# A two-layer hybrid block on one core: the opening loads reordered, low halves moved between engines, and a small transpose given another PSUM bank

## The diff under test

Six edits. (1) The loads of the positions and x are issued before weight piece 2, in place of behind it. (2) The low part of piece 3 goes from VectorE to GpSimd, and VectorE's place for it in the first norm is dropped. (3) ScalarE makes the high part of piece 3 before the squares of x, in place of behind them. (4) The transposes of the small columns claim bank 6 in the usual turn, in place of bank 3 outside it. (5) In the norms behind the mixer, VectorE prepares one piece ahead, in place of two, before the second half's scaling. (6) Before the first gate of the feed-forward block VectorE prepares two pieces ahead, in place of three.

```diff
         def vector_low(n):
...
-            return n in (0, 2, 3, HALVES + 4) or (part, i, b) in (("xv", 2, 0), ("xv", 2, 1), ("xv", 3, 0), ("xo", 3, 1))
+            return n in (0, 2, HALVES + 4) or (part, i, b) in (("xv", 2, 0), ("xv", 2, 1), ("xv", 3, 0), ("xo", 3, 1))
...
             for n in range(RAWS):
+                if n == 2:
+                    sp.dma_start(y_t[:, 0:S].bitcast(I32), pos_in.broadcast_to([P, S])).then_inc(pos_loaded, 16)
+                    sp.dma_start(x, x_in.rearrange("(c p) d -> p c d", p=P)).then_inc(x_loaded, 16)
                 sp.dma_start(raw[:, n, :], weights[n]).then_inc(raw_loaded[n], 16)
-                if n == 2:
-                    sp.dma_start(x, x_in.rearrange("(c p) d -> p c d", p=P)).then_inc(x_loaded, 16)
-                    sp.dma_start(y_t[:, 0:S].bitcast(I32), pos_in.broadcast_to([P, S])).then_inc(pos_loaded, 16)
...
-                def claim(what, reader, banks=range(7), turns=True):
+                def claim(what, reader, banks=range(7)):
                     b = min(banks, key=lambda b: ((b - turn[0]) % 8))
-                    if turns:
-                        turn[0] = (b + 1) % 8
+                    turn[0] = (b + 1) % 8
                     if b in last:
                         pe.wait_ge(*last[b][0].at(layer, last[b][1]))
...
-                o = claim("small_tok", (dve_gate, "x"), (3,), False)
+                o = claim("small_tok", (dve_gate, "x"), (6,))
                 pe.wait_ge(*act_copy.at(layer, "small"))
...
-            highs(act, done, HIGHS - 1)
+            highs(act, done, HIGHS)
...
                 if layer == 0:
-                    highs(act, done, HIGHS)
                     for j in range(4):
...
                 def prenorm(which, row, between=None):
                     dve.wait_ge(pre_loaded, 16 * (3 * layer + row + 1))
-                    if (layer, which) == (0, "mix"):
-                        low_parts(4)
...
                         for c in range(TILES):
                             scale_first(c)
-                        low_parts(ahead(product, 2))
+                        low_parts(ahead(product, 2 if part == "x" else 1))
...
                 for i in range(FF_SLOTS):
-                    low_parts(ahead(("gate", i), 2 if i else 3))
+                    low_parts(ahead(("gate", i), 2))
```

## What the kernel has to compute

```python
def reference(x, mem, positions, ...):
    for l in range(DEPTH):                      # DEPTH = 2
        h = _rms_norm(x, norm_mix_pre[l])
        y = _hybrid_mixer(h, positions, w_in[l], conv_w[l], a_log[l], dt_bias[l], gdn_norm[l], w_out[l], topk)
        x = x + _rms_norm(y, norm_mix_post[l])
        h = _rms_norm(x, norm_x_pre[l])
        mem_n = _rms_norm(mem, norm_mem[l])
        y = _memory_cross_attention(h, mem_n, w_xq[l], w_xkv[l], w_xo[l])
        x = x + _rms_norm(y, norm_x_post[l])
        h = _rms_norm(x, norm_ffn_pre[l])
        y = _swiglu(h, w_gu[l], w_down[l])
        x = x + _rms_norm(y, norm_ffn_post[l])
    return x
...
def _hybrid_mixer(h, positions, w_in, ...):
    proj = h @ w_in                             # split in a_q, a_k, a_v, i_q, i_k, i_w, b_qkv, b_a, b_b, g_a, g_b
    k = _rope(a_k.reshape(B, S, ATT_KV_HEADS, ATT_HEAD_DIM), positions)
    ki = _rope(i_k.reshape(B, S, 1, IDX_DIM), positions)[:, :, 0]
    wi = i_w * (IDX_HEADS ** -0.5)              # i_w, b_a, b_b and i_k are the "small" columns
    ...
```

## The kernel as it stood

| what | before |
| --- | --- |
| median of 3 runs | 1132.89 us (1132.62 to 1134.56) |
| the profiled execution: own time, span | 1134.56 us, 1132.8 us |
| TensorE busy | 1115.7 us, 98% |
| VectorE, ScalarE, GpSimd busy | 565.1, 567.0, 675.9 us |
| granted clock of TensorE, mean | 0.999 |
| TensorE's longest waits by line, total (times, longest) | L551 for xn 3.4 us (4, 1.3); L477 for the low part of h 1.7 us (2, 0.9); L477 for a low half 1.6 us (3, 0.6) |
| TensorE's share of the chain that ended last | 93% |

### Its profile

One profiled execution on the slowest core, in us unless ns is written; L12 is line 12 of the kernel. 1 busy time (PEld: TensorE's weight loads), 2 busy tenths in 40 slices (PEclk: granted clock), 3 DMA queues, 4 the chain that ended last, 5 costly groups with the idle time before them and its releaser, 6 DMA issues.

```text
span 1132.8 us, 19830 instructions
## 1 busy us (share of the span) xinstructions
PE 1115.7 (98%) x8108; PEld 1038.0 (92%) x8112; DVE 565.1 (50%) x1043; ACT 567.0 (50%) x894; POOL 675.9 (60%) x354
## 2 busy tenths in 40 slices
PE   8999999999999999999999999999999999999997
PEld 7999999998898899999899999999988979999996
DVE  6688558354513643534447856582635234212333
ACT  7546754334644544444464467543456545344443
POOL 4866767608673357644487758674297534576442
PEclk9999999999999999999999999999999999999999
DMA  7543444615543555555545434445155344555553
GB/s 283 172 146 133 166 126 170 172 37 184 188 164 122 179 172 186 185 185 184 184 156 170 154 134 151 141 163 149 57 193 197 112 167 152 186 185 184 186 186 112
DMA packets 63338, 183.41 MB, mean 162 GB/s; under 512 B 18576, under 2 KB 19088, under 8 KB 63248
## 3 DMA queue, kind: packets, MB, share of 16 engines
q1 hardware_dynamic: 47936, 172.51, 44.5%
q10 hardware_dynamic: 15312, 9.64, 3.1%
HBM read 179.51 MB, written 2.62 MB: 161 GB/s over the span
## 4 chain that ended last, share of the span: by engine, by line
PE 93%; DMA 3%; DVE 2%; ACT 1%; issue 1%; POOL 0%; DVEq 0%; POOLq 0%; ACTq 0%; SPq 0%
PE psum L477 26%; PE psum L478 26%; PE psum L479 26%; DMA sb_raw<-weights 2%; PE psum L614 1%; PE psum L905 1%; PE psum L884 1%; PE psum L658 1%; PE psum L641 1%; PE psum L790 1%; PE psum L797 1%; PE psum L625 1%; PE psum L751 1%; DVE sb_low L379 1%; PE psum L742 1%; PE psum L710 1%
## 5 line engine op out<-in xcount | busy, mean ns | idle before, releaser
L379 POOL TENSOR_TENSOR sb_low<-sb_raw,sb_high 128x1024 fp32r<-128x1024 f32 x260 | 625.9, 2419 | 340.7 <-ACT sb_high L369 329.3
L369 ACT ACTIVATE sb_high<-sb_raw 128x1024 fp32r<-128x1024 f32 x322 | 341.1, 1063 | 452.8 <-DMA sb_raw<-weights 399.1
L477 PE MATMUL psum<-sb_h_high,sb_high 128*128 128x256 f32 x1664 | 471.9, 284 | 2.2 <-DVE sb_h_low L1551 1.7
L479 PE MATMUL psum<-sb_h_high,sb_low 128*128 128x256 f32 x1664 | 469.6, 282 | 0.0
L478 PE MATMUL psum<-sb_h_low,sb_high 128*128 128x256 f32 x1664 | 469.3, 282 | 0.0
L477 PEld LDWEIGHTS psum<-sb_h_high,sb_high 128*128 128x128 f32 x1664 | 314.5, 189 | 5.2 <-DVE sb_h_low L1551 2.1
L478 PEld LDWEIGHTS psum<-sb_h_low,sb_high 128*128 128x128 f32 x1664 | 313.0, 188 | 0.8
L479 PEld LDWEIGHTS psum<-sb_h_high,sb_low 128*128 128x128 f32 x1664 | 312.6, 188 | 0.0
L379 DVE TENSOR_TENSOR sb_low<-sb_raw,sb_high 128x1024 fp32r<-128x1024 f32 x62 | 99.7, 1618 | 36.2 <-ACT sb_high L369 35.6
L1930 DVE SCALAR_TENSOR_TENSOR sb_sq<-sb_th,psum 128x512 f32<-128x512 f32 x22 | 15.1, 688 | 136.1 <-ACT sb_th L1362 136.1
L1701 DVE SCALAR_TENSOR_TENSOR sb_conv<-psum,sb_param,sb_conv 128x255 f32<-128x255 f32 (+1 forms) x144 | 58.3, 474 | 48.9 <-ACT sb_conv L1174 48.8
(11 more groups left out here) (278 smaller groups left out, 1579.0 us busy)
## 6 DMA issues: line engine op xcount, KB each, us to landing
sb_raw<-weights SPq DMA_DIRECT2D x322, 512.0 KB, 3.2
sb_pre_gain<-pre_gains ACTq DMA_DIRECT2D x6, 512.0 KB, 4.9
sb_post_gain<-post_gains ACTq DMA_DIRECT2D x6, 512.0 KB, 3.7
sb_kx<-mem SPq DMA_DIRECT2D x2, 512.0 KB, 4.6
sb_x<-x SPq DMA_DIRECT2D x1, 1024.0 KB, 10.8
t_dram<-sb_sq ACTq DMA_DIRECT2D x4, 256.0 KB, 2.9
out<-sb_x SPq DMA_DIRECT2D x4, 256.0 KB, 2.1
m_dram<-sb_m ACTq DMA_DIRECT2D x8, 64.0 KB, 2.0
```

The source lines that it names most:

```text
L369: nc.scalar.activation(high[:, n % HIGHS, :], raw[:, n % RAWS, :], ACT.Copy).then_inc(high_ready, 1)
L379: eng.tensor_tensor(low[:, k, :], raw[:, k, :], high[:, n % HIGHS, :].bitcast(F32), ALU.subtract).then_inc(low_ready[k], 1)
L477: pe.matmul(out, a[0], b[0], start=start, stop=False, **kw)
L479: return pe.matmul(out, a[1], b[0], start=False, stop=stop, **kw)
```

## Timing with the edit

Run time went up by 1.1%.

The changed kernel takes 1145.54 us (median; 1143.36 to 1146.69) against 1132.76 us for the kernel before beside it: a ratio of 1.0108, 95% interval 1.0095 to 1.0122, 12.8 us slower. In a later comparison it took 1146.98 us, a ratio of 1.0110 (1.0090 to 1.0130). The profiled execution took 1147.81 us, with a span of 1146.0 us and a mean granted clock of 0.993; the clocks of the other runs lie between 0.993 and 0.998. In the last experiment the profiled run was disturbed (1185.52 us, mean clock 0.882); it is left out of that kernel's median, and its trace is not used for TensorE's times.

What follows compares the result with a forecast made beforehand. TensorE, busy 1115.7 of 1132.8 us, was taken to bound the kernel. Small transposes 6.1, mix postnorm 0.6, first gate 0.4 and head 0.3 summed to 7.4 us slower: 1140.2 us, range 1138.3 to 1142.8.

Steps and rivals of the forecast that it cites:

- two waits at the small transposes: Small transposes, both layers: claiming bank 6 makes TensorE wait for VectorE's rotation of k; 6.1 us.
- low halves behind the mixer: Mix postnorm: the low half made ahead now starts with the row, done just when TensorE wants it; 0.3 us each layer.
- the first gate: First gate, layer 0 alone: its low half moves from 384.96 to behind the row at 388.97; 0.4 us.
- the head: Kernel opening: norm-dependent low halves start some 0.6 us later, existing idle hides most; 0.3 us.
- each layer therefore loses about 3.05 us: Small transposes: they wait from k's product to the end of k's rotation; 3.05 us a layer, 6.1 us together.
- let x arrive earlier: Head: x was to come earlier, with its squares behind two more high halves; part of the head's 0.3 us.
- two more high halves in front of the squares: Head: the squares of x now stand behind two more high halves; part of the head's 0.3 us.
- The way in which the forecast saw the kernel end not slower: Whole kernel: weight pipeline and VectorE run ahead, later waits vanish, head gains; 1132.5 us; chances 0.02 faster, 0.02 same.

Runs made afterwards that it cites:

- the last experiment: The changed kernel again (1146.98 us, 1.0110), beside the changed kernel with 13 unread matmuls before the claim of bank 6 (1143.67 us, 1.0092), both against the kernel before.

## Looking back

### Why the prediction was wrong

The forecast was 1140.2 us (1138.3 to 1142.8), slower by 7.4 us: 6.1 us for two waits at the small transposes, 0.6 us for low halves behind the mixer, 0.4 us at the first gate, 0.3 us at the head. Measured were 1145.5 us, 12.8 us slower. The direction and the main mechanism held; the sum stopped short.

**The main cause is the bank of the small transposes, and most of its price was foreseen.** Bank 6 had just been given to the product of k, so the transposes wait until VectorE has rotated k. The forecast took this from the code and the trace before and priced it at 3.05 us in each layer; TensorE's timeline afterwards shows 3.03 us twice. With bank 3 put back and all else as changed, the kernel took 1136.57 us, 1.0027 of before, in place of 1.0108: the bank is worth about 0.8%, 9 us of the 12.8. Bank 6 put alone into the kernel before cost 7.2 us (1141.08 against 1133.85 us; 1.0063, interval 1.0048 to 1.0078). The two halves measured apart, 0.63% and 0.27%, make less than the 1.08% measured together, but the intervals allow that they simply add.

**The step that failed is "each layer therefore loses about 3.05 us".** It took the wait to be the whole loss. Behind each stop the granted clock of TensorE stood at 0.50 (1.2 GHz) for some 6 to 7 us in the execution profiled, and the way from the transposes to the next logits took 14.58 and 14.50 us in place of 11.81 and 11.80: 2.77 and 2.70 us more. In the kernel before with bank 6 alone, 13 matmuls that nobody reads, put into each stop, kept the clock at 1.00, and that way took 11.82 and 11.81 us, although TensorE waited for the same rotation. So TensorE's standing still brings the low clock down on the work that follows. The Trainium skill, in "TensorE: Matmul & The Clock Gate" (Part 1: The HAM clock gate), says that the array's clock is passed at half rate or in full, according to how busy TensorE has been; the trace agrees, with 0.50 and 1.00 as the two levels around the stops.

In the kernel before, the longest stop after the start was 1.31 us, and no row there showed what 3 us would do. But the kernel held a sign of it that the forecast passed over: its `keep_busy` puts 12 and 2 matmuls that nobody reads in front of the transposes of the norm before the feed-forward block, where TensorE would otherwise wait for some 3.8 us. TensorE's rows before (some matmul records are missing):

```profile
372.04 2.54 PE L536 MATMUL psum<-sb_const_b 128*128 128x512 bf16 x11
375.88 1.32 PE L551 MATMUL psum<-sb_const,sb_region_a 128*128 128x128 f32 x8 [1.31 <-DVE sb_region_a L1541]
```

The granted clock stays at 1.00 there.

How much of the half clock remains at the end is less certain. The changed kernel with the stop filled took 1143.67 us against 1146.98 us without: 3.3 us by the medians, 2.0 us by the ratios to before, 1.0092 and 1.0110, whose intervals overlap. In the kernel before with bank 6 alone, filling the stop took off 1.2 us (1139.91 against 1141.08 us). The execution profiled, the slowest of its 21, shows more.

**The head was mis-sized: 0.3 us forecast, about 1.4 us measured.** The edits to the opening loads and to piece 3 alone made k's product 1.33 us late and the kernel 1.4 us slower (1.0016, interval 1.0004 to 1.0028). The trace before ends k's product later than other executions with the old head, 43.44 us against 42.28 and 42.21, so by traces the loss could be 2.5 us. The forecast let x arrive earlier. VectorE's instruction that waits for x started at 14.19 us before and at 14.46 after, although half a megabyte that had been loaded ahead of it now came behind it. The DMA view shows where the gain went. GB/s in 40 slices of the first 30 us, of the kernel before and then of the kernel with the head's edits alone:

```profile
GB/s 0 0 137 117 419 414 394 388 432 426 410 415 410 421 399 382 371 329 427 391 415 399 417 412 301 289 311 38 115 284 300 22 87 350 240 22 11 0 82 289
```

```profile
GB/s 0 0 115 128 398 426 395 422 410 426 324 60 209 407 431 431 421 415 410 421 426 410 381 395 399 421 404 208 5 104 344 251 0 153 366 180 0 0 0 0
```

From about 7.5 to 9.7 us the rate falls to 324, 60 and 209 GB/s; the same dip, to 59 to 67 GB/s, stands in all five traces with these loads reordered, and in none of the three with the old order. Against some 410 GB/s these three slices of 0.75 us are short of about 0.5 MB by estimate, as much as had been moved out of x's way. The load of the positions, 128 copies of one row, now stands ahead of x in the queue. That it causes the dip was not tried by itself. In the changed kernel weight piece 2 meanwhile landed later: ScalarE's rounding of it began at 15.45 us in place of 12.80, the squares of x behind it at 17.70 in place of 14.37, and the low halves that wait for the norm at 24.80 in place of 22.37, 2.4 us late and not 0.6. The forecast had put two more high halves in front of the squares; by the edit it is one, that of piece 3, as piece 2's stood there before too, and it is piece 2's late landing that counts. TensorE waited 0.64 and 1.57 us for low halves there and lost an older wait of 0.89, together 1.32.

**The low halves behind the mixer and at the gate were seen rightly in place, with sizes of the right order.** Behind the mixer 0.3 us a layer was forecast; TensorE waited 0.28 and 1.35 us in the execution profiled, 0.28 twice in the second profile of the same kernel. At the first gate 0.4 us was forecast and 1.32 and 0.69 us were measured in the two profiles, and 1.03 us with bank 3 put back. The low half did move behind VectorE's first step of the gate, which started at 396.94 us. In the trace before TensorE begins on that piece at 391.04 us, while the forecast itself had its low half done at 391 to 392, so the row would have carried up to 1 us.

**The way in which the forecast saw the kernel end not slower** was that stops let the weight stream run ahead so that later waits vanish. Some did: the trace after lacks waits of 0.42, 0.56, 0.60 and 0.79 us that the trace before has. Their sum, 2.4 us, is a quarter of what the bank costs, and such waits also differ between executions: the kernel before with bank 6 alone lacked the 0.89 us wait at 28.86 us, ahead of anything that its change touches, and the second profile of the changed kernel has 0.47, 0.60 and 0.90 us again at such places. So the stops are not shown to remove them.

The sum: 6.1 us of waits, 2.0 to 3.3 us of half clock, 1.4 us for the head and 1.3 us for the rest (1136.57 with all but the bank less 1135.26 for the head alone) make 10.8 to 12.1 us of the 12.8 measured. The difference is within the intervals.

### What to carry to other kernels

Before a shared buffer is given to another product, look up who had it last: the order of claims decided here that a tiny transpose waited for 2.9 us of VectorE work with TensorE at 98%. Price a stop of the bottleneck engine with what it does to the clock behind it, and read instruction counts beside busy time, as an engine at half clock looks fully busy. Where a stop can't be avoided, matmuls that nobody reads can keep the clock up: here the mean granted clock was 0.999 or 1.0 in seven of nine runs with them, and 0.997 and 0.994 in the others. Matmuls of that kind already in a kernel are a hint to ask what an unfilled stop would cost.

### What was not expected of the hardware

- The clock fell with a stop of 3.03 us in every one of the six stops profiled (two each in two profiles of the changed kernel and in one of the kernel before with bank 6 alone), but by amounts that differ: 2.77, 2.70, 2.83, 1.59, 1.40 and 2.66 us lost up to the logits. In the fourth it fell only when TensorE had been at work again for about 1.5 us.
- A load issued earlier, x, came no earlier (14.46 against 14.19 us), with the broadcast of the positions put ahead of it in the same queue.
- The same kernel's executions differ by waits of 0.3 to 1.6 us for weight pieces and rotations that come and go, and the kernel before ranges from 1130.56 to 1136.95 us over the comparisons; changes under 2 us need many runs.
